# A constant tile of 32 columns cut to 8 in a two-layer encoder trunk

### What is the reference?

```python
def rmsnorm(x, g):
    xf = x.astype(jnp.float32)
    y = xf * lax.rsqrt(jnp.mean(xf * xf, axis=-1, keepdims=True) + EPS)
    return (y * g.astype(jnp.float32)).astype(x.dtype)

def conv_ffn(h, w_up, conv_w, conv_b, w_down):
    u = h @ w_up
    u = lax.conv_general_dilated(u, conv_w, window_strides=(1,), padding=[(CONV_WIDTH - 1, 0)],
                                 dimension_numbers=('NWC', 'WIO', 'NWC'),
                                 feature_group_count=2 * D_FF) + conv_b
    a, b = jnp.split(u, 2, axis=-1)
    return (jax.nn.gelu(a, approximate=False) * b) @ w_down

def reference(x, ...):
    for i in range(DEPTH):
        j = i // N_MIXERS
        h = rmsnorm(x, norm1_g[i])
        if i % N_MIXERS == 0:
            x = x + swa_sink_attention(h, attn_w_qkv[j], attn_w_o[j], attn_q_gain[j], attn_k_gain[j], attn_sinks[j])
        else:
            x = x + retention(h, ret_w_in[j], ret_w_o[j])
        h = rmsnorm(x, norm2_g[i])
        x = x + conv_ffn(h, ffn_w_up[i], ffn_conv_w[i], ffn_conv_b[i], ffn_w_down[i])
    return x
```

### What was edited?

The tile mhalf gets 8 columns in place of 32. Its memset covers the whole tile, so it shrinks as well; its readers take the first 4 or 8 columns or fewer and are unchanged. The tile takes 32 bytes of each partition in place of 128, and all tiles allocated behind it start 96 bytes lower.

```diff
@@ -99,7 +99,7 @@
         ident = sb("ident", [P, P])
         ones = sb("ones", [P, 1])
         warm = sb("warm", [P, 1])
-        mhalf = sb("mhalf", [P, 32])
+        mhalf = sb("mhalf", [P, 8])
         sq = sb("sq", [P, 2, S])
         ssum = sb("ssum", [P, S])
         var = sb("var", [P, 2, PT])
```

### Where does the old version spend its time?

One profiled execution on the slowest core, in us unless ns is written; L12 is line 12 of the kernel. 1 busy time (PEld: TensorE's weight loads), 2 busy tenths in 40 slices (PEclk: granted clock), 3 DMA queues, 4 the chain that ended last, 5 costly groups with the idle time before them and its releaser, 6 DMA issues.

```text
span 1291.2 us, 15660 instructions
## 1 busy us (share of the span) xinstructions
PE 1269.8 (98%) x5824; PEld 1051.7 (81%) x5824; DVE 697.9 (54%) x868; ACT 476.3 (37%) x663; POOL 202.0 (16%) x199
## 2 busy tenths in 40 slices
PE   7989999999999999999999999999999999999999
PEld 7856888888888888888888888888788888888887
DVE  5466456666665233535534644635666666664221
ACT  5566344444443222333223233223444444442111
POOL 4762300000000000402401501501700000000000
PEclk9999999999999999999999999999999999999999
DMA  6200222222222323421221221221122222222322
GB/s 235 89 15 34 98 98 97 97 97 97 97 77 68 111 91 112 153 90 65 98 98 65 97 95 61 82 86 65 65 98 97 97 97 97 97 77 90 105 97 88
DMA packets 19986, 118.79 MB, mean 92 GB/s; under 512 B 2448, under 2 KB 2448, under 8 KB 9072
## 3 DMA queue, kind: packets, MB, share of 16 engines
q1 hardware_dynamic: 19296, 116.40, 25.3%
q10 hardware_dynamic: 432, 1.59, 0.4%
q0 software_dynamic: 224, 0.35, 0.1%
HBM read 116.23 MB, written 2.10 MB: 92 GB/s over the span
## 4 chain that ended last, share of the span: by engine, by line
PE 91%; POOL 4%; issue 2%; DVE 1%; ACT 1%; DMA 0%; SPq 0%; POOLq 0%; ACTq 0%; DVEq 0%
PE ps L1057 30%; PE ps L1058 30%; PE ps L1059 30%; POOL qs L933 1%; POOL ssum L911 1%; POOL x L1036 1%; PE ps L1134 1%; PE ps L1074 1%; PE ps L1082 0%; POOL qn L990 0%; PE ps L1181 0%; ACT ex L377 0%; DMA x<-in_xT 0%; POOL ra L945 0%; POOL kd L952 0%
## 5 line engine op out<-in xcount | busy, mean ns | idle before, releaser
L1057 PE MATMUL ps<-h_hi,w_hi 128*128 128x512 f32 x960 | 375.9, 392 | 2.4 <-DVE h_lo L543 2.3
L1058 PE MATMUL ps<-h_lo,w_hi 128*128 128x512 f32 x960 | 374.0, 390 | 0.0
L1059 PE MATMUL ps<-h_hi,w_lo 128*128 128x512 f32 x960 | 374.0, 390 | 0.0
L538 DVE TENSOR_TENSOR w_lo<-raw,w_hi 128x2048 fp32r<-128x2048 f32 (+2 forms) x117 | 249.7, 2135 | 149.9 <-ACT w_hi L287 149.7
L287 ACT ACTIVATE w_hi<-raw 128x2048 fp32r<-128x2048 f32 (+2 forms) x117 | 205.5, 1757 | 236.0 <-PE ps L1059 235.1
L1057 PEld LDWEIGHTS ps<-h_hi,w_hi 128*128 128x128 f32 x960 | 180.5, 188 | 40.7 <-DVE h_lo L543 3.9
L1059 PEld LDWEIGHTS ps<-h_hi,w_lo 128*128 128x128 f32 x960 | 180.5, 188 | 37.9
L1058 PEld LDWEIGHTS ps<-h_lo,w_hi 128*128 128x128 f32 x960 | 180.6, 188 | 36.4
L1058 PE MATMUL ps<-g_lo,w_hi 128*128 128x512 f32 x352 | 136.9, 389 | 0.0
L1057 PE MATMUL ps<-g_hi,w_hi 128*128 128x512 f32 x352 | 136.9, 389 | 0.0
L1059 PE MATMUL ps<-g_hi,w_lo 128*128 128x512 f32 x352 | 136.9, 389 | 0.0
(11 more groups left out here) (150 smaller groups left out, 1491.1 us busy)
## 6 DMA issues: line engine op xcount, KB each, us to landing
raw<-in_w_up SPq DMA_DIRECT2D x44, 1024.0 KB, 4.7
raw<-in_w_ret SPq DMA_DIRECT2D x32, 1024.0 KB, 4.8
raw<-in_w_dn SPq DMA_DIRECT2D x32, 704.0 KB, 4.0
raw<-in_w_q SPq DMA_DIRECT2D x4, 1024.0 KB, 4.9
raw<-in_w_ao SPq DMA_DIRECT2D x4, 1024.0 KB, 4.9
x<-in_xT SPq DMA_DIRECT2D x8, 256.0 KB, 5.8
out<-x SPq DMA_DIRECT2D x8, 256.0 KB, 5.2
raw<-in_w_kv SPq DMA_DIRECT2D x2, 512.0 KB, 5.3
```

The costliest lines, as they stand in the source:

```text
L538: nc.vector.tensor_tensor(w_lo[:, s, 0:cols], raw[:, s, 0:cols], w_hi[:, s, 0:cols].bitcast(F32), ALU.subtract).then_inc(w_lo_ok, 1)
L1057: nc.tensor.matmul(dst, st[0], mv[0], start=start, stop=False)
L1058: nc.tensor.matmul(dst, st[0], mv[1], start=False, stop=False)
L1059: return nc.tensor.matmul(dst, st[1], mv[0], start=False, stop=stop)
```

### How fast was the old version?

| | |
|---|---|
| median of 3 runs | 1292.47 us (1291.63 to 1293.06) |
| profiled execution | 1293.06 us, span 1291.2 us |
| PE busy | 1269.8 us (98%) |
| DVE, ACT, POOL busy | 697.9, 476.3, 202.0 us |
| granted clock, mean | 0.997 |
| chain, by engine | PE 91%, POOL 4%, issue 2%, DVE 1%, ACT 1% |

### Faster or slower?

With mhalf cut to 8 columns the kernel takes 1305.5 us (median, 1303.47 to 1306.06) against 1292.25 us: the ratio is 1.01, with a 95% interval from 1.0088 to 1.0112. It is slower by about 13 us.

The account below looks back on a forecast made before the run. The prediction took TensorE to bound the kernel, with matmuls 90% of the chain. With 0 us removed and 0 us added it forecast 1292.4 us, range 1289.5 to 1296.5.

Parts of the forecast that it names:

- The memset and the powers: GpSimd: the 144 ns memset ends long before the first power at 26.4 us, so 0 us gained; powers keep 1.0 and 1.65 us.
- the rows speak against a price for such a start: Tiles behind mhalf: starting 32 bytes differently within a 64-byte line costs nothing, judged by VectorE and GpSimd rows; 0 us added.
- The sum of 0 us: Whole chain: 0 us removed and 0 added, so 1292.4 us, apart from small changes in how GpSimd and VectorE meet.
- The other side: TensorE: roughly 1,700 matmuls with moving g, o or a each lose 12 ns, plus 20 us, 1312 us; slower had 0.16.

### Why was the prediction wrong?

- **What costs the 13 us.** The change makes every tile behind mhalf start 96 bytes lower, and so changes the distance between TensorE's moving operands g, a and o (behind mhalf) and its weights w_hi and w_lo (ahead of it). At the new distance a 128x512 matmul follows the last one after about 234.3 ns and not 226.8; 7.5 ns x 1,632 matmuls = 12.2 us of a span that grew by 13.3 us, and TensorE is the engine that sets the time. This is shown, not argued. With mhalf still at 8 columns and 96 bytes left free ahead of and behind these three pairs of tiles, the pairs had their old distance back, every other tile behind mhalf lay 96 bytes off its old place, and the time was 1293.13 us, 1.0002 times the kernel before (0.9993 to 1.0012). The remaining 1.1 us was not traced; runs of the kernel before differ among themselves by 1.4 us.
- **The memset and the powers.** The prediction held that the smaller memset gains nothing and that GpSimd's powers with mhalf keep their durations. That was right: the memset went from 144 to 123 ns, off the chain, and the eight-column powers take 1.65 us before and after.
- **The step that failed: "the rows speak against a price for such a start".** Its rows were of VectorE (reads of u four bytes apart, 750 and 746 ns) and of GpSimd (two halves of qs 32 bytes apart). These rows were read correctly, and those engines did stay at their times (gp<-y 683 and 684 ns); but none of them is TensorE, the engine whose rate is the kernel's time. The sum of 0 us carried the absence of a TensorE row as if it were a row of no price; the price was 7.5 ns per matmul.
- **The other side was named, with the wrong mechanism.** The prediction gave as the way to slower that each matmul with moving g, o or a loses 12 ns by its start within a 64-byte line, 1312 us. The operands were right and their number nearly (roughly 1,700, in fact 1,632), but the reason was wrong and so was the size. The 12 ns are 16 of 512 columns of a duration of 389 ns. The prediction says that the matmuls run back to back at that duration, but the durations overlap: 5,088 such matmuls at 389 ns would be 1,979 us, and the span is 1291.2 us. By the step of 227 ns the same sum gives 7 ns and about 1304 us. That this lies near the measured 1305.5 us is luck, as its reason does not hold. With g, o and a put back on a multiple of 64 bytes, but still at another distance from the weights, the kernel stayed at 1302.94 us (1.0072). With every tile 32 bytes off its old place, distances kept, it took 1291.89 us (0.9994).
- **It takes two.** With w_hi and w_lo moved by 32 bytes and everything behind them by 64, h kept its place and its distance from w changed; the kernel took 1323.48 us (1.0237 times before), and matmuls of h against w went from 227 to about 233 ns. Moving either operand is enough, and moving both together is free.
- **Not the other engines.** In a window of 6 us at the end of the changed kernel, where VectorE, ScalarE, GpSimd and DMA show no work at all, the matmuls are still 234 ns apart (27 are at work in the window, against 28 before). What reads SBUF beside the moving operand then is the next weight load, which takes 188 ns per matmul before and after and runs under it. That the two reads disturb each other is the reading that fits all six runs with moved tiles; no run took the weight loads away, so this is argued and not shown, and the way in which it happens is open. The Trainium skill, page "TensorE: Matmul & The Clock Gate", section "Step-by-step: what each phase is for", tells of two independent read ports, one for the moving operand and one for the weights, so that loading the next weights takes no read bandwidth from the running matmul. By that the distance between the two would not be expected to matter, and here the measurement decides: 227 against 234 ns.
- **Not the 16-byte lines either.** The Trainium skill, page "SBUF — State Buffer", section "Door 1: The DMA port swizzle", tells of 16-byte cachelines. The change shifts every tile by a multiple of 16, and so did a run that moved g by 16 and 80 bytes and o by 48 and 112; these moves cost 4 to 8 ns. A start that keeps to such a line is not free here.
- **The range and the chances.** The range ended at 1296.5 us and gave slower 0.16. The prediction itself had noted that TensorE had no row for a shifted operand, in a kernel in which matmuls are 90% of the chain and 1 ns on 1,632 matmuls is 1.6 us. An unmeasured price on the bounding engine should have taken more of the chances and widened the range.

### What carries over to other kernels?

A size of a tile that is "too large" can be padding that something relies on: when an allocation changes, list which tiles move against which, and look first at the pairs that the bounding engine reads together. Here that pair is TensorE's moving operand and its weights, and what to keep is their distance. In this kernel every multiple of 256 bytes that was tried is free, and most other distances cost about 3% of each fp32r matmul of 512 columns. Pin it by laying out the large operands first and the small tiles behind them, or with explicit padding that says what it is for.

### What did the runs show of the hardware that was not expected?

The step of a stream of 128x512 fp32r matmuls at a granted clock of 1 (2.4 GHz), by the distance of the moving operand from the weights, medians from start to start:

| distance against that of the kernel before, bytes | moving operands | ns |
|---|---|---|
| 0 | h, g, a, o | 226 to 227 |
| 0, both moved by 32 | h, g, a, o | 226 to 227 |
| +256 | g | 227 |
| +4 | a_hi | 238 to 241 |
| +16 | g_hi | 231 to 232 |
| -32 | h | 232 to 235 |
| +32 | g, a, o; w with h as the weights | 233 to 235 |
| +48 | o_hi | 233 |
| +64 | o | 226 to 232 |
| +68 | a_lo | 235 |
| +80 | g_lo | 235 |
| +112 | o_lo | 232 |
| +128 | a | 231 to 232 |
| -64 | g, a, o | 233 to 234 |
| -96 (the change) | g, a, o | 234 to 235 |

Every distance tried that is no multiple of 256 bytes from the old one costs something in at least two of the three products, and the price does not grow with the distance. The one group that does not pay is o_lo at +64, with 226 ns. The rows for +4, +16, +48, +64, +68, +80, +112, +128 and +256 come from two kernels that were run once each.

VectorE, ScalarE and GpSimd showed no such price: between the kernel before and the one after, gp<-y, y<-u and the powers kept their times within 4 ns. Their operands mostly moved together, but not all: in three of the runs the distance between g_hi and gp changed, by 32, 96 and 112 bytes, and VectorE's g_lo<-gp,g_hi took 692 to 693 ns in each, as before.
